# Streaming encoder layer on eight cores: another order of the opening's projection units, value products, x tiles and identity matmuls

### Which function is being tuned?

```python
h = rmsnorm(x, norm_gain)                      # (tokens, 1024)
z = h @ w_in                                   # q 1024 | k 256 | v 256 | ag | pu | pg | ma | mp, 1024 each
q = rmsnorm(q.reshape(B, N, 16, 64), q_gain)   # per head
k = rmsnorm(k.reshape(B, N, 4, 64), k_gain)
attn_o = window attention(q, k, v, rel_bias, sinks)
pool_o = (multi-scale trailing mean(pu) - pu) @ pool_w * pool_scale
a = (attn_o * silu(ag)) @ w_attn_br
p = (pool_o * silu(pg)) @ w_pool_br
y = x + (sigmoid(ma) * a + sigmoid(mp) * p) @ w_out
```

### Which lines change?

The tables of unit numbers are replaced. The four units of query blocks 4 to 7 on the first chunk are taken out of their place and put at positions 12, 17, 22 and 27 of the list of units. Behind the sixth unit stand the transposes of tiles 4, 5 and 6 and the value products of tiles 0, 1 and 2. The "setup" step (a small float32 lookup product) stands behind unit number 10. Identity matmuls of 256 columns (`warm`: 8, 4 and 5 of them) are put between the first transposes. SyncE sends for x tiles 4 to 6 when tile 3 has landed and for tile 7 when tile 6 has; before, tiles 5, 6 and 7 waited for weight blocks. ScalarE waits for a tile of x only if it squares it itself.

```diff
-TURNED_AT = dict(zip(range(4, NT + 1), (4, 6, 8, 11, 14, 17, 20, 23, 26, 29, 32, 34, 36)))
-VALUES_AT = {0: 10, 1: 12, 2: 13, 3: 15, 4: 16, 5: 18, 6: 19, 7: 21, 15: 39, 16: 41}
+ALL_UNITS = [(typ, i, c) for c in range(NCH) for typ, i in UNITS]
+LATER = [("q", i, 0) for i in range(4, 8)]
+TURNS = [a for a in ALL_UNITS if a not in LATER]
+for n, a in zip((12, 17, 22, 27), LATER):
+    TURNS.insert(n, a)
+
+SQUARED_AT = {5: 1, 6: 4, 7: 7}
+NORMED_AT = {5: 2, 6: 5, 7: 8}
+TURNED_AT = dict(zip(range(8, NT + 1), (12, 15, 19, 22, 26, 31, 33, 36, 38)))
+VALUES_AT = {3: 7, 4: 9, 5: 11, 6: 13, 7: 16, 15: 39, 16: 41}
+for t, u in TURNED_AT.items():
+    SQUARED_AT[t] = u - 3
+    NORMED_AT[t] = u - 2
...
         xb(t - 1)
+        step("warm", 8 if t == 2 else 4)
     xb(3)
+    step("warm", 5)
...
-    turns = {u: t for t, u in TURNED_AT.items()}
-    norms = {u - 3: t for t, u in TURNED_AT.items()}
-    squares = {u - 4: t for t, u in TURNED_AT.items()}
+    turns = {10: 7, **{u: t for t, u in TURNED_AT.items()}}
+    norms = {u: t for t, u in NORMED_AT.items()}
+    squares = {u: t for t, u in SQUARED_AT.items()}
     vals = {u: t for t, u in VALUES_AT.items()}
-    for c in range(NCH):
-        for n, (typ, i) in enumerate(UNITS):
-            u = c * n_u + n
-            unit(typ, i, c)
...
-        if c == 0:
+    step("xq", 4)
+    step("xa", 4)
+    for u, (typ, i, c) in enumerate(TURNS):
+        unit(typ, i, c)
...
+        if u == 5:
+            for t in range(3):
+                if t < 2:
+                    xb(4 + t)
+                values(t)
+            xb(6)
+        if u == 10:
             step("setup", banks=[bk.use(5)])
-        if c == 1:
+        if u == 19:
             step("toeplitz")
...
             e.wait_ge(x_in[3], 16)
-            x_load(e, 4)
+            for t in range(4, 7):
+                x_load(e, t)
+            e.wait_ge(x_in[6], 16)
+            x_load(e, 7)
             e.dma_start(out=tb, in_=rb).then_inc(rb_in, 16)
...
-            e.wait_ge(w_in[number[("k", 1, 0)]], 16)
-            x_load(e, 5)
-            e.wait_ge(w_in[number[("q", 1, 0)]], 16)
-            x_load(e, 6)
-            e.wait_ge(w_held[3], 16)
-            x_load(e, 7)
...
                 elif kind == "xq":
...
-                    e.wait_ge(x_in[t % XS], 16 * (t // XS + 1))
                     if t not in BY_VECTOR:
+                        e.wait_ge(x_in[t % XS], 16 * (t // XS + 1))
...
+                elif kind == "warm":
+
+                    for _ in range(a[0]):
+                        e.matmul(pb[4][:, 0:256], lhsT=ident, rhs=cm[:, :], start=True, stop=True)
```

More of the change, by code:

```diff
@@ L117, in plan @@
         xb(t - 1)
+        step("warm", 8 if t == 2 else 4)
     xb(3)
-    n_u = len(UNITS)
-    turns = {u: t for t, u in TURNED_AT.items()}
-    norms = {u - 3: t for t, u in TURNED_AT.items()}
-    squares = {u - 4: t for t, u in TURNED_AT.items()}
+    step("warm", 5)
+    turns = {10: 7, **{u: t for t, u in TURNED_AT.items()}}
+    norms = {u: t for t, u in NORMED_AT.items()}
+    squares = {u: t for t, u in SQUARED_AT.items()}
     vals = {u: t for t, u in VALUES_AT.items()}
-    for c in range(NCH):
-        for n, (typ, i) in enumerate(UNITS):
-            u = c * n_u + n
-            unit(typ, i, c)
[L130 to L137, removed]
-        if c == 0:
+    step("xq", 4)
+    step("xa", 4)
+    for u, (typ, i, c) in enumerate(TURNS):
+        unit(typ, i, c)
+        if u in turns:
+            xb(turns[u])
+        if u in vals:
+            values(vals[u])
+        if u in squares:
+            step("xq", squares[u])
+        if u in norms:
+            step("xa", norms[u])
+        if u == 5:
[5 more added lines that the diff above has]
+        if u == 10:
             step("setup", banks=[bk.use(5)])
-        if c == 1:
+        if u == 19:
             step("toeplitz")
```

### What did one profiled run look like?

How to read it: one execution, slowest core, us unless ns; L and a number is a source line. 1 busy time by engine, 2 the same in 40 slices (tenths; PEclk the granted TensorE clock), 3 DMA queues, 4 the chain that set the end, 5 groups by cost and what they waited for, 6 DMA issues and landing times.

```text
span 671.5 us, 13401 instructions; the slowest of 8 cores (665.5 to 671.5 us)
## 1 busy us (share of the span) xinstructions
PE 641.1 (95%) x4408; PEld 377.3 (56%) x4408; DVE 314.9 (47%) x540; ACT 292.0 (43%) x554; POOL 172.8 (26%) x237
## 2 busy tenths in 40 slices
PE   4769999899999999999999999999999999999998
PEld 2326655455567777666555555555555555555554
DVE  4355685402003344569687676888522221222243
ACT  4457788846333333333678755645211111111100
POOL 4001000100026774642101122343223232333300
PEclk9989999999999999999999999999999999999999
DMA  7999982913221220422525434354677966553364
GB/s 161 202 248 189 102 148 61 145 16 47 33 32 17 43 37 2 64 32 32 89 33 80 59 54 65 56 108 68 132 190 168 183 139 131 112 113 64 62 187 150
DMA packets 37331, 64.70 MB, mean 96 GB/s; under 512 B 4721, under 2 KB 18993, under 8 KB 37266
## 3 DMA queue, kind: packets, MB, share of 16 engines
q0 software_dynamic: 18624, 31.79, 31.7%
q1 hardware_dynamic: 18640, 32.06, 18.1%
q10 hardware_dynamic: 2, 0.00, 0.0%
HBM read 83.45 MB, written 12.64 MB: 143 GB/s over the span
## 4 chain that ended last, share of the span: by engine, by line
PE 86%; DMA 6%; issue 2%; ACT 2%; DVE 1%; POOL 1%; SPq 0%; ACTq 0%; DVEq 0%; POOLq 0%
PE psum L1092 65%; PE psum L1159 9%; DMA arena<-wts 3%; PE psum L1182 3%; PE psum L1214 3%; PE psum L1149 2%; DMA gp<-x 2%; PE psum L1242 2%; PE psum L1225 1%; ACT ga L815 1%; PE psum L1140 1%; DMA ring<-wts 1%; ACT ga L817 0%; PE psum L1124 0%; POOL ring L680 0%
## 5 line engine op out<-in xcount | busy, mean ns | idle before, releaser
L1092 PE MATMUL psum<-hT,ring 128*128 128x416 bf16 x1520 | 292.4, 344 | 1.3 <-DVE hT L926 1.1
L1092 PEld LDWEIGHTS psum<-hT,ring 128*128 128x128 bf16 x1520 | 147.1, 99 | 122.3 <-issue 16.4
L680 POOL DMA_DIRECT2D ring<-wts x114 | 62.2, 548 | 245.7 <-PE psum L1092 218.9
L893 ACT ACTIVATE arena<-psum 128x416 bf16<-128x416 f32 x48 | 24.8, 517 | 129.5 <-PE psum L1092 129.5
L1053 DVE SCALAR_TENSOR_TENSOR arena<-arena,psum 128x416 f32<-128x416 bf16 x48 | 28.2, 588 | 108.3 <-PE psum L1092 108.3
L848 ACT ACTIVATE arena<-psum 128x1024 bf16<-128x1024 f32 (+1 forms) x66 | 65.3, 989 | 23.5 <-PE psum L1182 22.1
L1159 PE MATMUL psum<-ring,hT 128*128 128x256 bf16 (+1 forms) x544 | 65.2, 273 | 0.0
L1092 PE MATMUL psum<-qm,ring 128*128 128x416 bf16 x320 | 62.9, 339 | 1.2 <-DMA ring<-wts 0.7
L1092 PE MATMUL psum<-gp,ring 128*128 128x416 bf16 x320 | 62.9, 339 | 0.0
L1159 PEld LDWEIGHTS psum<-ring,hT 128*128 128x128 bf16 (+1 forms) x544 | 52.7, 98 | 11.7 <-issue 1.5
L1092 PE MATMUL psum<-ga,ring 128*128 128x416 bf16 x320 | 58.5, 339 | 0.0
(11 more groups left out here) (91 smaller groups left out, 675.0 us busy)
## 6 DMA issues: line engine op xcount, KB each, us to landing
ring<-wts POOLq DMA_DIRECT2D x114, 256.0 KB, 4.6
gp<-x SPq DMA_DIRECT2D x16, 512.0 KB, 9.7
yT<-arena SPq DMA_DIRECT2D x36, 208.0 KB, 2.4
arena<-xT SPq DMA_DIRECT2D x6, 832.0 KB, 5.9
scr<-ga SPq DMA_DIRECT2D x1, 3072.0 KB, 33.4
arena<-xT SPq DMA_DIRECT2D x12, 208.0 KB, 4.8
arena<-scr SPq DMA_DIRECT2D x4, 512.0 KB, 8.0
arena<-wts POOLq DMA_DIRECT2D x4, 256.0 KB, 20.9
```

The source lines that it names most:

```text
L680: e.dma_start(out=ring[:, i % RING, :], in_=wts[STORED.index((typ, j))]).then_inc(w_in[i % RING], 16)
L893: e.activation(out=th[:, n_m % 2, w, :], in_=pb[b][:, 0:CH], func=AF.Tanh, scale=0.5).then_inc(emptied[b], 1)
L1092: ins = e.matmul(pb[b][:, 0:CH], lhsT=wb[:, kc, :], rhs=src(kc, c), start=(kc == 0), stop=(kc == 7))
```

### How fast was the old version?

| | before |
|---|---|
| median of 3 runs | 673.84 us (672.55 to 718.22) |
| the profiled execution | 673.15 us |
| its span (slowest core, core 6) | 671.5 us |
| spans of the eight cores | 665.5 to 671.5 us |
| PE busy | 641.1 us (95%) |
| PE weight load busy | 377.3 us (56%) |
| VectorE, ScalarE, GpSimd busy | 314.9, 292.0, 172.8 us |
| chain that ended last | PE 86%, DMA 6%, issue 2%, ACT 2% |

### What happened to the run time?

The edit hardly moved the run time (+0.48%).

The changed kernel takes 676.41 us (median of 6 runs, 675.11 to 677.66) against 673.43 us of the kernel before (6 runs). The ratio is 1.0048, 95% interval 1.0031 to 1.0065: slower by half a per cent, 3.2 us. One of the six runs of the kernel before took 718.22 us, in a slower state into which any kernel here can fall; ratios are of the other runs. The profiled execution took 677.5 us, its span is 676.0 us on core 5.

A forecast was written before the change was run, and what follows sets the result against it. TensorE idling behind ScalarE and full DMA bounds the opening, ScalarE later. Start 8.1 us earlier, less 6.3 and 0.7 owed, plus 2.6 done and 1.3 clock, less 1.5 for ScalarE: net 3.5, 670.3 us, range 664 to 676.

The forecast's parts named there:

- work owed: Behind the second chunk's start: four units, 6.3 us, and the lookup, 0.7, still to do; three value products, 2.6, already done.
- Everything behind it: After 133 us: all TensorE work, which should only shift in time.
- The four units add some 6 us of ScalarE work ..., which gives back about 1.5 us: Between 80 and 133 us: ScalarE, already 86% busy, gets some 6 us more work, costing about 1.5 us.
- The second chunk starts near 40.5 us instead of 48.6: Opening: starting after six units instead of ten, behind eight weight blocks, brings the second chunk 8.1 us forward.
- the eighth block: Opening: the last weight block needed before the second chunk, forecast to be there near 37 us.
- About 1.3 more if TensorE isn't at half clock when it resumes: At the second chunk's start: a further gain of about 1.3 us if TensorE resumes above half clock.
- The identity matmuls save little: Opening, first units: little saved, because these units then outrun their weights; no size given.
- The way to the other side that was named: Opening: x tiles take half the DMA or more, eighth block at 43 us, about 678 us; no separate chance given.

### Why was the prediction wrong?

The prediction was 670.3 us, 3.5 us faster; the kernel takes 676.41 us, 3.2 us slower by the ratio. **The main cause is the order of the list on VectorE and ScalarE, in two places, worth 5.2 us together:** tiles 8 to 16 are normalised one unit closer to their transpose than before, and tile 6 is squared and normalised ahead of the copy of tile 4, which TensorE waits for. The changed kernel with both places put right takes 0.9971 of the kernel before instead of 1.0048.

In the prediction's own terms, mean of the eight cores in one profiled execution of each kernel: the second chunk was to start 8.1 us earlier and started 3.9 earlier. The stretch from there to the first gate activation was to grow by 5.9 us (4.4 of work owed, 1.5 given back to ScalarE), less 1.3 us for a better clock, and grew by 8.2. These two miss by 4.2 and 3.6 us, together 7.8. So the first gate came 4.3 us later instead of 3.5 us earlier. Everything behind it took as long as before (533.8 and 533.7 us), as was predicted.

- **"The four units add some 6 us of ScalarE work ..., which gives back about 1.5 us" failed.** It took ScalarE's share for the only thing that could hold TensorE in the stretch. The diff also squares and normalises tiles 8 to 16 three and two units ahead of the transpose instead of four and three, and that term was not in the sum. Eight transposes waited 4.5 us for their normalised tile on every core, none before. TensorE idled 4.2 us more in the stretch than in the kernel before, not 1.5. With the old distances put back alone it idled 1.8 us more, near the 1.5 predicted for ScalarE, and the ratio fell from 1.0048 to 1.0009, 2.6 us.
- **"The second chunk starts near 40.5 us instead of 48.6" failed too, at both ends.** The start was 42.0 us in the mean of the cores, though the weights came sooner than predicted: the first value product, which needs the eighth block, started at 33.4 us on the slowest core (31.2 to 34.1 over the eight), not behind 37. The step left out that the copy of tile 4 stood in VectorE's order behind the normalisation of tile 6. TensorE waited 1.2 to 3.4 us for it, and on six of the eight cores the next products ran wholly or partly at half pace. With tile 6 moved behind tile 4 alone the start was 39.2 us, and the ratio 1.0010 instead of 1.0048: 2.6 us. The Trainium skill ("PSUM — Partial Sum Buffer", Engine vs sequencer instructions) calls the queues of ScalarE and VectorE strict first in, first out; the trace agrees, the copy of a tile transposed at 31.7 us began at 36.14 us, behind the normalisation that began at 34.94.
- **The 48.6 us was the start on the slowest core alone.** The mean of the eight is 45.9 us, so the change gained 3.9 us in the mean and 5.2 on that core (48.67 to 43.49), not 8.1.
- **"About 1.3 more if TensorE isn't at half clock when it resumes" was taken back elsewhere.** The first unit of the second chunk did take 1.57 us instead of 2.90 (2.84 to 2.95 over the cores). But the half clock had moved ahead of it, to the value products: the granted clock was 0.71 in the mean from 36.9 to 42.7 us in the changed kernel (1.2 and 2.4 GHz mixed), after a stretch (31.6 to 36.9 us) in which TensorE was busy 1.7 of 5.3 us. Sixteen of these products took 3.23 us there, and 2.14 with tile 6 moved. In the kernel before, the slow unit, core 6:

```profile
48.67 2.90 PE L1092 MATMUL psum<-hT,ring 128*128 128x416 bf16 x8
```

- **"The identity matmuls save little"** was near the truth, but they rather cost. They shorten the first 24 matmuls from 7.0 to 4.4 us, and TensorE then waits the time out, for weights or for ScalarE at an x tile. Taken out of the kernel with both places put right, the ratio went from 0.9971 to 0.9938, with intervals that touch.
- **The way to the other side that was named, x tiles that take the DMA from the weights, was not the one.** The time came near its 678 us for another reason. Weights moved 1.04 MB in ten microseconds against 1.05 before, and with the x tiles sent for in the old way the changed kernel took 1.0095.
- **What brought the second chunk forward was in the main the x tiles sent for earlier.** From 18 to 50 us TensorE of the kernel before waited 6.6 us for ScalarE, which stood behind x tiles, and 0.2 us for weights (means of the cores). With the new order but the x tiles sent for in the old way the second chunk started at 44.7 us, 1.2 earlier than before; with the early x tiles at 42.0. The kernel before was not run with the early x tiles alone, so it is open whether the new order of units is needed for the gain.
- With both places put right the change as a whole is a gain: the second chunk starts 7.2 us earlier and the kernel is 0.3% faster than before, 0.6% without the identity matmuls.

### What carries over to other kernels?

When steps are moved in a list that several engines walk in order, follow each moved step on every engine: a copy that TensorE waits for must not stand behind work that waits for something late, and a producer should keep the units of lead that it had. Compare the distance between producer and consumer before and after, not only the amount of work. And take a time that is to be gained as the mean of all cores: the slowest core's own start (48.67 us here, with a mean of 45.9) overstates what the change can give back.

### What did the runs show of the hardware?

The clock record of the kernel before shows 1.00 from 18.2 to 25.5 us, core 6, but the matmuls came at half pace then. Two groups of matmuls of TensorE, and three weight loads beside the first:

```profile
18.26 7.23 PE L1092 MATMUL psum<-hT,ring 128*128 128x416 bf16 x24 [1.05 <-DVE hT L926]
18.57 0.15 PEld L1092 LDWEIGHTS psum<-hT,ring 128*128 128x128 bf16 x1 [0.20 <-issue]
18.91 0.15 PEld L1092 LDWEIGHTS psum<-hT,ring 128*128 128x128 bf16 x1 [0.20 <-issue]
19.26 0.15 PEld L1092 LDWEIGHTS psum<-hT,ring 128*128 128x128 bf16 x1 [0.20 <-issue]
25.51 1.57 PE L1092 MATMUL psum<-hT,ring 128*128 128x416 bf16 x8
```

A matmul of 416 columns started every 0.35 us, and in a later unit of the same kernel every 0.176 (eight in 1.41 us). The Trainium skill ("TensorE: Matmul & The Clock Gate", Wait — 56ns, not 53.3ns?) gives start-to-start distances of the columns over 1.2 GHz when cold, and over 2.4 GHz plus about 2.5 ns when warm; for 416 columns that is an estimate of 347 and 176 ns, and the trace agrees with both. So near the opening the pace of the matmuls tells the clock and the record doesn't.

In the changed kernel with both places put right, on core 1, the same 24 took 4.38 us behind the identity matmuls between the transposes. TensorE then waited 3.33 us, and the next eight took 2.98 us instead of 1.57.
